# The last batch of a gathered expert layer in three parts, and the last tile scaled and stored by halves

## The diff under test

The last batch of the last tile is worked on in three parts: rows 0 and 1, row 2, and row 3. Each part has its own dot products, its own run through the small operations of the coefficients, its own counts of the semaphores between VectorE and ScalarE, and its own diagonals. TensorE's instructions are the same. All other batches are one part, as before. The last tile's scaling is two operations of 512 columns, each followed by a store of its half.

```diff
+def parts_of(n):
+    return ((0, 2), (2, 3), (3, 4)) if n == TILES * NBATCH - 1 else ((0, BATCH),)
...
 # ScalarE, batch
-                eng.wait_ge(arg_ready, n + 1)
-                activation(g_exp[:, u, :], g_arg[:, u, :], ACT.Exp, scale=-GELU_B).then_inc(gexp_ready, 1)
-                eng.wait_ge(coef_ready, n + 1)
-                if n >= 2:
-                    eng.wait_ge(v_done, by_pe_before(n - 1))
-                for s in range(BATCH - by_dve(n)):
-                    activation(diag[:, BATCH * u + s, :], ident[:], ACT.Copy,
-                               scale=coef[:, u, s:s + 1]).then_inc(diag_ready, 1)
+                for i, (a, z) in enumerate(parts_of(n)):
+                    eng.wait_ge(arg_ready, n + 1 + i)
+                    activation(g_exp[:, u, a:z], g_arg[:, u, a:z], ACT.Exp, scale=-GELU_B).then_inc(gexp_ready, 1)
+                    eng.wait_ge(coef_ready, n + 1 + i)
+                    if n >= 2:
+                        eng.wait_ge(v_done, by_pe_before(n - 1))
+                    for s in range(a, min(z, BATCH - by_dve(n))):
+                        activation(diag[:, BATCH * u + s, :], ident[:], ACT.Copy,
+                                   scale=coef[:, u, s:s + 1]).then_inc(diag_ready, 1)
...
 # ScalarE, last
-                store(j)
+                for half in range(2):
+                    at = slice(512 * half, 512 * half + 512)
+                    eng.wait_ge(out_ready, j + 1 + half)
+                    eng.dma_start(out[P * j:P * (j + 1), at], staging(j)[:, at]).then_inc(out_stored, 16)
...
 # VectorE, batch: the dot products and the small operations, now functions of a part
+            def dot(j, n, u, s):
...
+                if s == BATCH - 1 or n == TILES * NBATCH - 1:
+                    link(ins)
+            def coefficients(j, b, u, first, end, done):
+                a, arg, co = act[:, u, first:end], g_arg[:, u, first:end], coef[:, u, first:end]
+                dve.tensor_tensor(co, a, gate[:, j % 2, BATCH * b + first:BATCH * b + end], ALU.mult)
...
+                for i, (first, end) in enumerate(parts_of(n)):
+                    for s in range(first, end):
...
+                        dot(j, n, u, s)
+                    coefficients(j, b, u, first, end, n + 1 + i)
...
 # VectorE, last
-                dve.scalar_tensor_tensor(out=staging(j), in0=py[:], scalar=rs2[:, 3:4], in1=gf_b[:],
-                                         op0=ALU.mult, op1=ALU.mult).then_inc(out_ready, 1)
+                for half in range(2):
+                    at = slice(512 * half, 512 * half + 512)
+                    dve.scalar_tensor_tensor(out=staging(j)[:, at], in0=py[:, at], scalar=rs2[:, 3:4], in1=gf_b[:, at],
+                                             op0=ALU.mult, op1=ALU.mult).then_inc(out_ready, 1)
```

More of the change, by code:

```diff
@@ L784, in _ @@
                            "softmax": softmax, "root of": root_of, "tile": store, "end": last})
-            eng.wait_ge(out_stored, 16 * TILES)
+            eng.wait_ge(out_stored, 16 * (TILES + 1))
         @block.vector
@@ L959, in topk @@
                 (find_first, find_second, choose, pick)[p](f, h)
[L961 to L977, removed]
+            def dot(j, n, u, s):
+                slot, lap, _ = PLACES[BATCH * n + s]
+                row = row_of(BATCH * n + s)
+                eng.wait_ge(row_in[slot], 16 * (lap + 1))
+                ins = dve.tensor_tensor_reduce(out=row[:, 0:D], in0=row[:, 0:D], in1=h2_of(j),
+                                               scale=1.0, scalar=0.0, op0=ALU.mult, op1=ALU.add,
+                                               accum_out=act[:, u, s:s + 1])
+                if s == BATCH - 1 or n == TILES * NBATCH - 1:
[3 more added lines that the diff above has]
+                dve.tensor_tensor(co, a, gate[:, j % 2, BATCH * b + first:BATCH * b + end], ALU.mult)
                 link(dve.tensor_tensor(arg, a, a, ALU.mult))
@@ L980, in batch @@
                 dve.tensor_tensor(arg, arg, a, ALU.mult).then_inc(arg_ready, 1)
-                eng.wait_ge(gexp_ready, n + 1)
-                link(dve.tensor_scalar(a, g_exp[:, u, :], 1.0, None, ALU.add))
+                eng.wait_ge(gexp_ready, done)
+                link(dve.tensor_scalar(a, g_exp[:, u, first:end], 1.0, None, ALU.add))
                 link(dve.reciprocal(a, a))
                 dve.tensor_tensor(co, co, a, ALU.mult).then_inc(coef_ready, 1)
+            def batch(j, b, u):
+                n = NBATCH * j + b
+                for i, (first, end) in enumerate(parts_of(n)):
+                    for s in range(first, end):
+                        if j > 0 and b == 0 and s == 2:
+                            eng.wait_ge(v_done, by_pe_before(n))
+                            dve.tensor_copy(staging(j - 1), py[:]).then_inc(py_copied, 1)
+                        dot(j, n, u, s)
+                    coefficients(j, b, u, first, end, n + 1 + i)
                 for i in range(by_dve(n)):
```

## What the kernel has to compute

```python
def expert_block(args):
    hb, ib, gb = args                       # 128 tokens, their expert numbers and gates
    u = u_tab[ib]
    act = jax.nn.gelu(jnp.einsum('td,ted->te', hb, u))
    return jnp.einsum('te,ted->td', gb * act, v_tab[ib])
...
h2 = rmsnorm(h_res, norm2_g)
h_res = h_res + peer_layer(h2, ...)         # expert_block over four tiles of 128 tokens
out = rmsnorm(h_res, final_g)
return out[:, N_META:]
```

## The kernel as it stood

| | before |
|---|---|
| time, median of 3 (lowest to highest) | 1692.52 us (1690.72 to 1696.7) |
| the profiled execution's own time | 1694.93 us |
| its span in the trace | 1693.2 us |
| busy: TensorE, VectorE, ScalarE, GpSimd | 90%, 71%, 20%, 38% |
| data moved by DMA over the span | 382 GB/s |
| chain that ended last, by engine | PE 54%, DMA 29%, VectorE 11%, ScalarE 2% |

### Its profile

The page is one execution under the profiler, slowest core; times in us unless marked ns, Lnnn a source line. Parts: engine busy times, 40 slices in busy tenths (PEclk is TensorE's granted clock), DMA queues, the critical chain, the costliest instruction groups (busy, mean ns, idle before and its releaser), DMA issues.

```text
span 1693.2 us, 17676 instructions
## 1 busy us (share of the span) xinstructions
PE 1516.3 (90%) x5988; PEld 928.8 (55%) x5988; DVE 1199.0 (71%) x3408; ACT 343.7 (20%) x988; POOL 636.8 (38%) x520
## 2 busy tenths in 40 slices
PE   8998899999998999999989998889987787878786
PEld 7887566656664666677767554445542333333332
DVE  0302877987756778888788677777777777777774
ACT  1312112221112333332111212111111111111111
POOL 0000333333422343433434345545555545444440
PEclk9999999999998999999999999999999899899989
DMA  8457999989999999999999999999999999999994
GB/s 301 173 197 263 376 405 384 388 336 367 422 420 421 417 366 356 390 346 408 421 421 421 408 417 421 421 421 421 420 422 422 421 420 420 421 419 415 414 414 176
DMA packets 91594, 647.16 MB, mean 382 GB/s; under 512 B 10224, under 2 KB 12272, under 8 KB 13552
## 3 DMA queue, kind: packets, MB, share of 16 engines
q0 software_dynamic: 73728, 536.90, 77.4%
q1 hardware_dynamic: 15584, 103.37, 15.6%
q10 hardware_dynamic: 2192, 5.77, 0.9%
HBM read 643.90 MB, written 2.10 MB: 382 GB/s over the span
## 4 chain that ended last, share of the span: by engine, by line
PE 54%; DMA 29%; DVE 11%; ACT 2%; issue 2%; POOL 2%; DVEq 0%; POOLq 0%; ACTq 0%
PE py L1289 23%; DMA rows<-table,idx 22%; DMA front<-table,idx 6%; PE pf L1075 6%; DVE rows L971 4%; PE px L1253 3%; PE pf L1144 3%; PE pf L1194 2%; PE pf L1067 2%; PE pf L1106 2%; PE pf L1208 2%; PE pf L1089 2%; PE px L1120 2%; PE pf L1155 1%; PE pf L1101 1%
## 5 line engine op out<-in xcount | busy, mean ns | idle before, releaser
L550 POOL DMA_INDIRECT rows<-table,idx x440 | 545.0, 1239 | 927.5 <-PE py L1289 621.7
L1289 PE MATMUL py<-rows,diag 128*128 128x512 f32 x1460 | 698.7, 631 | 116.2 <-ACT diag L568 116.2
L1289 PEld LDWEIGHTS py<-rows,diag 128*128 128x128 f32 x1460 | 287.6, 202 | 486.8 <-issue 325.7
L971 DVE CUSTOM_DVE_ANT_0 rows<-rows,h 128x1024 f32<-128x1024 f32 x348 | 411.3, 1222 | 95.9 <-DMA rows<-table,idx 94.9
L568 ACT ACTIVATE g_exp<-g_arg 128x4 f32<-128x4 f32 x128 | 26.2, 205 | 898.7 <-DVE g_arg L980 898.7
L1289 PE MATMUL py<-front,diag 128*128 128x512 f32 x288 | 135.4, 621 | 26.7 <-ACT diag L568 26.7
L568 ACT ACTIVATE diag<-ident,coef 128x128 f32<-128x128 f32 x437 | 141.7, 391 | 83.0 <-DVE coef L984 81.7
L1075 PE MATMUL pf<-front,wring 128*128 128x144 f32 (+1 forms) x640 | 148.0, 389 | 2.5 <-DVE front L800 2.5
L971 DVE CUSTOM_DVE_ANT_0 rows<-rows,front 128x1024 f32<-128x1024 f32 x92 | 110.2, 1223 | 40.5 <-DMA rows<-table,idx 40.2
L550 POOL DMA_INDIRECT front<-table,idx x72 | 90.8, 1260 | 89.7 <-PE py L1289 55.3
L1075 PEld LDWEIGHTS pf<-front,wring 128*128 128x128 f32 x640 | 99.6, 190 | 44.1 <-issue 3.7
(11 more groups left out here) (162 smaller groups left out, 1498.2 us busy)
## 6 DMA issues: line engine op xcount, KB each, us to landing
wring<-weights SPq DMA_DIRECT2D x96, 1024.0 KB, 8.7
rows<-table,idx POOLq DMA_INDIRECT x440, 16.4
x<-x ACTq DMA_DIRECT2D x4, 512.0 KB, 7.3
front<-xT ACTq DMA_DIRECT2D x1, 1536.0 KB, 8.0
front<-table,idx POOLq DMA_INDIRECT x72, 21.0
sk_sb<-sk SPq DMA_DIRECT2D x1, 1024.0 KB, 18.9
out<-x ACTq DMA_DIRECT2D x2, 512.0 KB, 5.9
out<-h ACTq DMA_DIRECT2D x2, 512.0 KB, 7.7
```

What stands on the lines that cost most here:

```text
L550: nc.gpsimd.indirect_dma_start(out=row_of(SEL * j + at), out_offset=None, in_=table, in_offset=bass.IndirectOffsetOnAxis(ap=idx[:, j % 2, ...
L971: ins = dve.tensor_tensor_reduce(out=row[:, 0:D], in0=row[:, 0:D], in1=h2_of(j), scale=1.0, scalar=0.0, op0=ALU.mult, op1=ALU.add, accum_o ...
L1289: ins = mm(py[:, 512 * half:512 * half + 512], diag[:, BATCH * u + s, :], row[:, D + 512 * half:D + 512 * half + 512], start=False, stop=F ...
```

## Timing with the edit

About level: a run takes 0.18% less time than it did.

| | before | after |
|---|---|---|
| time, median (lowest to highest), 22 runs each | 1695.18 us (1690.72 to 1699.95) | 1691.21 us (1689.02 to 1695.45) |
| ratio after to before, 95% interval | | 0.9982 (0.9976 to 0.9989) |
| the profiled execution's own time, its span | 1694.93 us, 1693.2 us | 1691.05 us, 1689.3 us |

The kernel is a little faster: 0.18% of 1695.18 us is 3.1 us, with an interval from 1.9 to 4.1 us. The medians in the table are 3.97 us apart, the means of the same runs (1694.98 and 1691.83) 3.15; the text goes by the ratio. The 22 runs of before lie higher than the first three did (1692.52 us).

A forecast was written before the change was run, and what follows sets the result against it. The kernel follows the gather until the last rows land; the change acts on the last 17 us. TensorE's gap (-2.8 us) and the halved scaling and store (-0.3 us) sum to -3.1 of 1692.5 us: 1689.4 us, range 1686.5 to 1692.6.

The forecast's parts named there:

- the two terms of the sum: In the last 17 us: TensorE's gap ahead of the last batch, -2.8 us, and the last tile's scaling and store, -0.3 us.
- The two extra chains of small operations hide under TensorE: Last batch: VectorE's added coefficient chains cost nothing, as TensorE still has work; last coefficient at 1680.0, 0.6 us later.
- The gap goes, -2.8 us: Between TensorE's last two batches: its whole idle time of 2.79 us, spent waiting for all four coefficients, disappears.
- TensorE does the last batch's rows one behind the other at full clock: Last batch on TensorE: from 1677.14 two rows take it to 1680.7, the third to 1682.5, the fourth to 1684.3.
- The halves, -0.3 us: Last tile's end: two scalings about 0.1 us longer together, first store under the second scaling, last store half as large.
- The level: Whole kernel: base time of 1692.5 us before the change, from which 1689.4 us was predicted.
- The way to the other side: Last batch and store: extra chains and second store's issue hide under nothing, about 0.6 us slower, 1693.1 us; slower 0.04.

## Looking back

### Why the prediction was right in its sum, and where its steps were off

The prediction said 3.1 us faster (0.18%), and 3.1 us was measured: ratio 0.9982, interval 0.9976 to 0.9989, 22 runs on each side. That the two agree so closely is partly luck: the two terms of the sum were together about 0.45 us too small, and a loss by TensorE's clock was left out. The main cause of the gain is that the split removes TensorE's wait ahead of the last batch. Before, all four coefficients of that batch waited for its last row, and TensorE stood idle for 2.79 us after the batch before it. With the parts the first two rows' diagonals are there before TensorE asks, and its two last batches run as one piece. With the parts alone, the last tile scaled and stored whole, the kernel was 2.2 us faster (0.8 to 3.7); with the halves alone, the last batch in one part, the time lay between 0.8 us faster and 2.5 us slower. That last kernel differs from the kernel after in the split and in nothing else, which leaves the split as the cause.

Point by point:

- *The two extra chains of small operations hide under TensorE.* Right. The last coefficient comes 10.3 us after the batch's first dot product starts (the prediction had 10.6; before the change it was 10.0), and its diagonal is ready (at 1678.17) while TensorE is still in the first of the last batch's four rows. At full clock TensorE would have been in the second, with about 2 us left before it needs that diagonal. With one chain less (two parts of two rows) the tail, from that dot product to the end of the span, was 20.21 us, the same as with three parts once the lower clock's 1.69 us are taken off.
- *The gap goes, -2.8 us.* Right in kind and a little small: from the first product of the batch before last to the last product's end it was 17.07 us before and 14.02 us without the gap at full clock (with two parts of two rows), 3.05 us less. The 0.26 us beyond the idle time come from the products following one another without a break: 14.02 us for the two batches where each by itself takes 7.13.
- *TensorE does the last batch's rows one behind the other at full clock, about 1.78 us each, as soon as the batch before last is done after 7.13 us.* This step failed in the profiled execution. It took the full clock for granted. TensorE's granted clock was 0.77 in 5 us of the batch before last, that batch took 8.83 us, and both took 15.71 us. Where a wait follows, it takes up such a loss: in the kernel with the halves alone an earlier batch took 8.83 us, the wait behind it was 1.12 us instead of 2.80, and the next batch started no later for it. No run had the fall in the batch before last with the wait still behind it. With the parts there is no wait left to take the loss up. The profiled pair shows it: from that first product on, the kernel after is shorter by 1.86 us, not by the 3.55 us that the two terms give at full clock (3.05 and 0.50). How often the lower clock falls there over many executions stays open; the profiles of the four kernels with split last batches had it three times in the batch before last and once not at all.
- *The halves, -0.3 us.* Mis-sized: the trace shows -0.50 us from TensorE's end to the span's. The scaling takes 1.41 instead of 1.28 us, as thought, but a store of half the tile lands 2.0 us after its issue where the whole one took 2.6. The times cannot show a term of this size.
- *The level.* 1692.5 us, the median of three runs, was too low a base: 22 runs of the same kernel gave 1695.18, 2.7 us more. The predicted 1689.4 us is 1.8 us below the measured 1691.21 for that reason. The predicted difference agrees with the ratio; the medians alone, 3.97 us apart, would make it 0.9 us too small.
- *The way to the other side*, two chains and a second issue that hide under nothing, did not come: with the three parts TensorE's last two batches run through without a wait for any part's chain.

The spans of the two profiles differ by 3.90 us, which looks like a larger gain. But 2.04 us of it are there when the last batch's first dot product starts, before the change acts, and in code that is the same. The kernel with the halves alone started that dot product at 1671.62, 2.2 us later than before, so the change is no likely source of the 2.04 us.

The Trainium skill, page "Perfetto Trace Analysis", section "Optimizing Scalar/DVE Operations", says that where ScalarE or VectorE are not saturated but leave bubbles on another engine, breaking up their instructions may let work end sooner; the traces agree, with 2.79 us of TensorE's waiting gone for two more chains on VectorE. The Trainium skill, on the same page, section "DMA Optimizations", says the same of splitting transfers when the DMA engines are idle; the trace agrees, with 0.50 us less from TensorE's last product to the end of the span.

### What to carry to other kernels

Where a batch waits for its last row only so that one chain of small operations can serve all its rows, look at the very last batch: nothing behind it hides the wait. No run here split any other batch. Splitting pays until the engine that uses the results has work in hand for as long as the last chain takes: here two parts of two rows did as much as three parts, with nothing to spare. Judge such a gain inside the tail, from a point that the change doesn't move: single executions of this kernel differ by more than the change is worth. And a wait that is removed no longer takes up what the waiting engine loses ahead of it: here 1.69 of the 3.05 us won between the last two batches went to TensorE's lower clock in the profiled execution.

### What the hardware showed that was not expected

TensorE's granted clock fell in a stretch in which it was busy throughout, after an idle time of 2.80 us: with the parts alone, 0.67 in 1670 to 1675 with 5.00 of 5 us busy. In the same place, after the same 2.80 us, the kernel with two parts of two rows kept 1.00. Batches of four rows took 7.13 us at full clock and 8.83 us with such a fall, and which batch it met changed from one profiled execution to the next: it met neither of the last two in the kernel before, and the last one in the kernel with the halves alone. Why it met one and not another stays open.

```profile
1670.00:1675.00 5.00, 5.00 (x8) 2.05 (x9) 3.38 (x12) 1.42 (x6) 0.00 (x0) 0.67 0.06 26
```

```profile
1670.00:1675.00 5.00, 4.34 (x10) 2.01 (x11) 3.41 (x11) 1.48 (x5) 0.00 (x0) 1.00 0.06 26
```

The first line is of the kernel with the parts alone, the second of the one with two parts of two rows. Behind the window and its length comes TensorE's busy time in us, with the number of its products; the granted clock, as a share of full speed, is the third figure from the end.

The Trainium skill, page "TensorE: Matmul & The Clock Gate", section "What's actually happening", names 1.2 and 2.4 GHz as the two states of the clock. The rows agree in so far as the mean of a stretch (0.67 to 0.89) lies between half and full speed.
